# A mixture-of-experts tail in which gated rows are added onto the residual by DMA, and routing lists are built in another order

## What was changed

- The gates are no longer applied at the end. A second table matmul puts each slot's gate into `gsl`, and the eviction of an expert's result multiplies by it (ScalarE's per-partition scale).
- The residual `xN` (2 MB) is stored to `sum_scratch` as the experts begin. Each expert's indirect DMA adds its rows there (`compute_op=ALU.add`), by the token list `idt`, and waits for the one before; `idy` is gone.
- At the end 2 MB are loaded (two 128-token tiles on each of two queues), ScalarE squares, VectorE scales; VectorE's and TensorE's gated sums are gone.
- Lists for overflow blocks are built inside the branch (`o_lists`); ahead of the experts only the number of such blocks is made. The exponentials of the gates move ahead of ScalarE's conversions and copies in routing.
- Expert 1's rows are transposed after expert 0's gate matmuls, not before. The next expert's sigmoid stands ahead of the evictions.
- Two loads in the weight stream wait for other things (`xg` 0 in place of `hd` 3; the gates per slot in place of the gates).

```diff
-    idy, idt = sb("idy", [P, NBLK], U32), sb("idt", [P, NBLK], U32)
+    idt, gsl = sb("idt", [P, NBLK], U32), sb("gsl", [P, NBLK])
+    keep = sb("keep", [P, 48])
...
-    yd = nc.dram_tensor("y_scratch", [2 * T, D], F32, kind="Internal").ap()
+    od = nc.dram_tensor("sum_scratch", [T, D], F32, kind="Internal").ap()
...
-    Y = [at("Y", O_HL + 4096 * k, [4, 1024]) for k in range(2)]
-    LASTTILE = 3
-    gdg, fs2 = at("gdg", O_SCR, [2, 128]), at("fs2", O_SCR + 256, [1])
+    Y, Ysq = at("Y", O_HL, [4, 1024]), at("Ysq", O_HL + 4096, [4, 1024])
...
-        table(0, 64, Oty)
+        table(0, 32, Ot)
         for m in range(4, 8):
             token_major(m)
-        table(1, 16, Rty)
+        table(1, 64, Og)
...
         turn_x(0)
-        turn_x(1)
         half_mm(0, "g", 0)
         half_mm(0, "g", 1)
+        turn_x(1)
         for x in range(NEXP):
...
-        p.stage("final")
-        i = LASTTILE
-        ft = [ps.take(("ft", q), ("dve", "res", i)) for q in range(2)]
-        p.wait_ge(*done("act", "y", NEXP - 1, 1))
-        p.wait_ge(*done("sp", "past"))
-        p.wait_ge(*done("act", "past"))
-        p.wait_ge(*done("dve", "past"))
-        for q in range(2):
-            e.matmul(ft[q].t[:, :], ident, xN[:, i, q * 512:(q + 1) * 512], start=True, stop=False)
-        p.wait_ge(*done("dve", "gdiag"))
-        for k in range(2):
-            p.wait_ge(*done("dma", "ga", k, i))
-            for q in range(2):
-                ins = e.matmul(ft[q].t[:, :], gdg[:, k, :], Y[k][:, i, q * 512:(q + 1) * 512], start=False, stop=(k == 1))
-                if k:
-                    ins.then_inc(*p.inc("ft", q))
...
+        p.wait_ge(*done("dve", "ee"))
+        e.activation(ee, ee, ACT.Exp).then_inc(*p.inc("ee"))
+        e.activation(dd, dd, ACT.Exp).then_inc(*p.inc("dd"))
...
-        turn_x(1)
         for n in U_E["g", 0]:
             use(n)
+        turn_x(1)
+        p.wait_ge(*done("act", "xN", 7))
+        e.dma_start(od.rearrange("(i p) d -> p i d", p=P), xN[:, :, :]).then_inc(*p.land("od"))
+
+        def sigmoid(x):
+            p.wait_ge(*done("pe", "use", U_E["g", x][1]))
+            if x > 1:
+                p.wait_ge(*done("pe", "a", x - 2))
+            e.activation(ac[x % 2], ps["eg", x].t[:, :], ACT.Sigmoid).then_inc(*p.inc("sig", x))
+
+        sigmoid(0)
...
+            if x + 1 < NEXP:
+                sigmoid(x + 1)
             p.wait_ge(*done("pe", "use", U_E["d", x][1]))
             if x > 2:
                 p.wait_ge(*done("dma", "yb", x - 3))
+            p.wait_ge(*done("dve", "tab", 1))
             for q in range(2):
-                copy(yb[x % 3][:, q * 512:(q + 1) * 512], ps["ed", x, q].t[:, :], p.inc("y", x, q))
+                e.activation(yb[x % 3][:, q * 512:(q + 1) * 512], ps["ed", x, q].t[:, :], ACT.Copy,
+                             scale=gsl[:, x:x + 1]).then_inc(*p.inc("y", x, q))
...
-        for i in range(LASTTILE):
-            p.wait_ge(*done("dve", "f1", i))
-            e.activation(Y[0][:, i, :], xN[:, i, :], ACT.Square, accum_out=fs[:, i:i + 1]).then_inc(*p.inc("fsq", i))
+        for i in range(4):
+            p.wait_ge(*done("dma", "ga", i))
+            e.activation(Ysq[:, i, :], Y[:, i, :], ACT.Square, accum_out=fs[:, i:i + 1]).then_inc(*p.inc("fsq", i))
             p.wait_ge(*done("act", "fsq", i))
             rooted(i)
-        i = LASTTILE
-        for q in range(2):
-            p.wait_ge(*done("pe", "ft", 1))
-            e.activation(Y[0][:, i, q * 512:(q + 1) * 512], ps["ft", q].t[:, :], ACT.Square,
-                         accum_out=(fs[:, i:i + 1], fs2[:, :])[q]).then_inc(*p.inc("fsq", i, q))
-        p.wait_ge(*done("dve", "fsum"))
-        rooted(i)
...
-        TT(Oty[:, :, 0:32], O8, valt.unsqueeze(2).broadcast_to([P, 8, 32]), ALU.mult, "Ot")
-        TT(Oty[:, :, 32:64], O8, valy.unsqueeze(2).broadcast_to([P, 8, 32]), ALU.mult, "Oy")
+        TT(Ot, O8, valt.unsqueeze(2).broadcast_to([P, 8, 32]), ALU.mult, "Ot")
...
-        numbers("tt", 0, ps["tab", 0].t[:, 0:32], 0, idt)
+        t = ps["tab", 0].t[:, 0:32]
+        p.wait_ge(*done("pe", "tab", 0))
+        TS(tv[:, 0, :], t, 0.5, 4097.0, ALU.is_lt, ALU.mult)
+        p.wait_ge(*p.own())
+        e.scalar_tensor_tensor(out=tv[:, 1, :], in0=t, scalar=-1.0, in1=tv[:, 0, :], op0=ALU.add, op1=ALU.add).then_inc(
+            *p.inc("tab", 0))
+        p.wait_ge(*p.own())
+        copy(idt[:, 0:32], tv[:, 1, :], p.inc("idt"))
+        p.wait_ge(*done("act", "dd"))
+        e.tensor_reduce(pg, ee, AX.X, ALU.add).then_inc(*p.inc())
+        TS(gk[:, 0, :], dd, 1.0, None, ALU.add)
+        p.wait_ge(*p.own())
+        TT(pg, pg, gk[:, 0, :], ALU.mult)
+        p.wait_ge(*p.own())
+        e.reciprocal(gk[:, 0, :], pg).then_inc(*p.inc())
+        p.wait_ge(*p.own())
+        TT(gk[:, 1, :], gk[:, 0, :], dd, ALU.mult, "gk")
+        p.wait_ge(*p.own())
+        TT(Og8, O8, gk.rearrange("p k i -> p (k i)").unsqueeze(2).broadcast_to([P, 8, 32]), ALU.mult)
+        p.wait_ge(*p.own())
+        copy(Og[:, :, 0:32], Og8, p.inc())
+        p.wait_ge(*p.own())
+        TT(Og[:, :, 32:64], Og8, Og[:, :, 0:32].bitcast(F32), ALU.subtract, "R", 1)
         convert(U_E["g", 0][1])
-        numbers("ty", 0, ps["tab", 0].t[:, 32:64], 0, idy)
         TS(nov, cnt, 128.5, None, ALU.is_gt)
-        TS(q12, p12, 127.5, None, ALU.is_gt)
         for lim in (256.5, 384.5):
-            p.wait_ge(*p.own())
             TS(oi, cnt, lim, None, ALU.is_gt)
-            TS(u12, p12, lim - 1.0, None, ALU.is_gt)
             p.wait_ge(*p.own())
             TT(nov, nov, oi, ALU.add)
-            TT(q12, q12, u12, ALU.add)
+            p.wait_ge(*p.own())
+        e.tensor_reduce(ovf[:, 0:1], nov, AX.X, ALU.add).then_inc(*p.inc())
         p.wait_ge(*p.own())
-        p.wait_ge(*done("pool", "z32"))
-        e.tensor_tensor_scan(oi, nov, z32[:, :], 0.0, ALU.add, ALU.add).then_inc(*p.inc())
-        e.scalar_tensor_tensor(out=p12, in0=q12, scalar=-128.0, in1=p12, op0=ALU.mult, op1=ALU.add).then_inc(*p.inc())
-        TS(u12, q12, 0.5, None, ALU.is_gt)
+        copy(ovi[:, 8:9], ovf[0:1, 0:1], p.inc("ovi"))
...
+        gates_ = ps["tab", 1].t
+        p.wait_ge(*done("pe", "tab", 1))
+        copy(gsl[:, 0:32], gates_[:, 0:32], p.inc())
         p.wait_ge(*p.own())
...
-        copy(ovi[:, :], ovf[0:1, :], p.inc("ovi"))
-        numbers("tt", 1, ps["tab", 1].t[:, 0:7], 32, idt)
-        numbers("ty", 1, ps["tab", 1].t[:, 8:15], 32, idy)
-
-        def gates():
-            p.wait_ge(*done("act", "dd"))
...
-            TT(gk[:, 1, :], gk[:, 0, :], dd, ALU.mult, "gk")
-            p.wait_ge(*done("dve", "gk"))
-            for k in range(2):
-                ins = e.tensor_scalar(gdg[:, k, :], ident, gk[:, k, LASTTILE:LASTTILE + 1], None, ALU.mult)
-            ins.then_inc(*p.inc("gdiag"))
-
-
+        TT(gsl[:, 0:32], gsl[:, 0:32], gates_[:, 32:64], ALU.add, "tab", 1)
...
         p.wait_ge(*done("dma", "fg"))
-
-        def inverted(i):
+        for i in range(4):
             f = fs[:, 4 + i:5 + i]
             p.wait_ge(*done("act", "frt", i))
             e.reciprocal(f, f).then_inc(*p.inc("f2", i))
             p.wait_ge(*done("dve", "f2", i))
-            return f
-
-        def scaled(i):
-            f = inverted(i)
-            e.scalar_tensor_tensor(out=xN[:, i, :], in0=xN[:, i, :], scalar=f, in1=fgb, op0=ALU.mult,
-                                   op1=ALU.mult).then_inc(*p.inc("res", i))
-
-        for i in range(LASTTILE):
-            for k in range(2):
-                p.wait_ge(*done("dma", "ga", k, i))
-                if k:
-                    p.wait_ge(*done("dve", "f0", i))
-                e.scalar_tensor_tensor(out=xN[:, i, :], in0=Y[k][:, i, :], scalar=gk[:, k, i:i + 1], in1=xN[:, i, :],
-                                       op0=ALU.mult, op1=ALU.add).then_inc(*p.inc("f%d" % k, i))
-            if i:
-                scaled(i - 1)
-        i = LASTTILE
-        p.wait_ge(*done("act", "fsq", i, 1))
-        TT(fs[:, i:i + 1], fs[:, i:i + 1], fs2[:, :], ALU.add, "fsum")
-        scaled(i - 1)
-        f = inverted(i)
-        for q in range(2):
-            p.wait_ge(*done("pe", "ft", 1))
-            sl = slice(q * 512, (q + 1) * 512)
-            ins = e.scalar_tensor_tensor(out=xN[:, i, sl], in0=ps["ft", q].t[:, :], scalar=f, in1=fgb[:, sl], op0=ALU.mult,
-                                         op1=ALU.mult)
-        ins.then_inc(*p.inc("res", i))
-
+            e.scalar_tensor_tensor(out=Y[:, i, :], in0=Y[:, i, :], scalar=f, in1=fgb, op0=ALU.mult, op1=ALU.mult).then_inc(
+                *p.inc("res", i))
...
-            p.wait_ge(*done("dve", "idty", 0))
-            e.indirect_dma_start(out=yd[:, :], out_offset=bass.IndirectOffsetOnAxis(ap=idy[:, x:x + 1], axis=0),
-                                 in_=yb[x % 3], in_offset=None, bounds_check=2 * T - 1, oob_is_err=False).then_inc(
-                *p.land("yb%d" % (x % 3), "yb", x))
```

(163 more changed lines are left out.)

28 lines of the change are left out of this document (2 added, 26 removed).

## What the kernel has to compute

```python
def hierarchical_moe(h, rg_w, rg_b, re_w, re_b, w_gate, w_up, w_down):
    ...
    top_val, top_idx = lax.top_k(in_group, TOP_K)
    gate = p_grp * jax.nn.softmax(top_val, axis=-1)
    expert_id = grp[:, None] * EXPERTS_PER_GROUP + top_idx.astype(jnp.int32)
    ...
        return (jax.nn.silu(a) * u) @ w_down[e]        # a = xb @ w_gate[e], u = xb @ w_up[e]
    ...
    ys = ys * slot_gate[:, None].astype(ys.dtype)
    out = jnp.zeros((T, D), ys.dtype).at[slot_tok].add(ys)

def second_block(...):
    ...
        x = x + hierarchical_moe(h, ...)
    return rmsnorm_2(x, final_norm_g)
```

## The kernel as it stood

| | |
|---|---|
| time, median of 3 runs (lowest to highest) | 1761.8 us (1758.54 to 1763.59) |
| the profiled execution's own time, its span | 1763.35 us, 1761.5 us |
| TensorE matmul busy | 1674.0 us (95%) |
| VectorE, ScalarE, GpSimd busy | 68%, 50%, 6% |
| mean granted TensorE clock | 0.972 of full speed |
| chain that ended last | TensorE 86%, VectorE 7%, ScalarE 2%, DMA 2% |
| HBM read, written | 325.70 MB, 20.97 MB |

### Its profile

One profiled execution on the slowest core, in us unless ns is written; L12 is line 12 of the kernel. 1 busy time (PEld: TensorE's weight loads), 2 busy tenths in 40 slices (PEclk: granted clock), 3 DMA queues, 4 the chain that ended last, 5 costly groups with the idle time before them and its releaser, 6 DMA issues.

```text
span 1761.5 us, 19059 instructions
## 1 busy us (share of the span) xinstructions
PE 1674.0 (95%) x7798; PEld 1321.7 (75%) x7798; DVE 1206.4 (68%) x1376; ACT 876.1 (50%) x995; POOL 110.2 (6%) x139
## 2 busy tenths in 40 slices
PE   5999998989999999999999999799999999999994
PEld 2768875658988888888887667678888888888882
DVE  7545857776653434345497765589898989898983
ACT  6423234443342323232533124468878887878772
POOL 0000021000000000000000220100101010101000
PEclk9999998999999999999999989899999999999997
DMA  9106730012132222220221001379999999999983
GB/s 377 63 25 262 275 119 1 0 48 96 72 120 96 96 94 97 91 98 28 97 95 62 34 25 50 118 272 360 369 378 376 373 362 363 364 363 377 376 304 153
DMA packets 54524, 322.81 MB, mean 183 GB/s; under 512 B 12577, under 2 KB 13089, under 8 KB 17826
## 3 DMA queue, kind: packets, MB, share of 16 engines
q1 hardware_dynamic: 42480, 305.81, 46.2%
q0 software_dynamic: 9216, 8.42, 1.4%
q10 hardware_dynamic: 2738, 7.33, 1.1%
HBM read 325.70 MB, written 20.97 MB: 197 GB/s over the span
## 4 chain that ended last, share of the span: by engine, by line
PE 86%; DVE 7%; ACT 2%; DMA 2%; issue 1%; POOL 0%; SPq 0%; DVEq 0%; POOLq 0%; ACTq 0%
PE ps L530 33%; PE ps L1331 18%; PE ps L1358 10%; PE ps L709 3%; PE ps L685 2%; PE ps L1220 2%; PE ps L928 2%; PE ps L1317 2%; DVE scr L2326 2%; PE ps L742 1%; DVE wlo L2016 1%; PE ps L1060 1%; DMA xT<-in_x 1%; PE ps L665 1%; ACT whi L1419 1%
## 5 line engine op out<-in xcount | busy, mean ns | idle before, releaser
L2016 DVE TENSOR_TENSOR wlo<-raw,whi 128x2048 fp32r<-128x2048 f32 x268 | 606.3, 2282 | 166.8 <-ACT whi L1419 166.4
L1419 ACT ACTIVATE whi<-raw 128x2048 fp32r<-128x2048 f32 x268 | 508.5, 1914 | 202.1 <-PE ps L530 103.2
L530 PE MATMUL ps<-hH,whi 128*128 128x512 f32 x560 | 223.0, 398 | 0.0
L530 PE MATMUL ps<-hL,whi 128*128 128x512 f32 x560 | 221.1, 395 | 0.0
L530 PE MATMUL ps<-hH,wlo 128*128 128x512 f32 x560 | 221.1, 395 | 0.0
L1331 PE MATMUL ps<-whi,xH 128*128 128x512 f32 x512 | 204.2, 399 | 0.0
L1331 PE MATMUL ps<-whi,xL 128*128 128x512 f32 x512 | 201.1, 393 | 0.0
L1331 PE MATMUL ps<-wlo,xH 128*128 128x512 f32 x512 | 200.2, 391 | 0.0
L530 PEld LDWEIGHTS ps<-hH,wlo 128*128 128x128 f32 x560 | 105.0, 188 | 25.7
L530 PEld LDWEIGHTS ps<-hL,whi 128*128 128x128 f32 x560 | 105.1, 188 | 25.4 <-issue 0.5
L530 PEld LDWEIGHTS ps<-hH,whi 128*128 128x128 f32 x560 | 105.1, 188 | 25.3 <-issue 0.5
(11 more groups left out here) (498 smaller groups left out, 2786.8 us busy)
## 6 DMA issues: line engine op xcount, KB each, us to landing
raw<-in_experts SPq DMA_DIRECT2D x192, 1024.0 KB, 7.5
raw<-in_streamed SPq DMA_DIRECT2D x92, 1024.0 KB, 4.8
xT<-in_x SPq DMA_DIRECT2D x1, 2048.0 KB, 17.4
h_scratch<-hN ACTq DMA_DIRECT2D x4, 512.0 KB, 2.6
Y<-y_scratch SPq DMA_DIRECT2D x4, 512.0 KB, 7.8
Y<-y_scratch ACTq DMA_DIRECT2D x4, 512.0 KB, 8.1
out<-xN SPq DMA_DIRECT2D x4, 512.0 KB, 2.6
ctxT<-in_ctx SPq DMA_DIRECT2D x1, 1024.0 KB, 18.7
```

The source lines that it names most:

```text
L530: ins = e.matmul(o, l, r, start=(i == 0), stop=(i == len(prs) - 1))
L1419: e.activation(u.hi, u.raw, ACT.Copy).then_inc(*p.inc("hi", n, on="hi"))
L2016: e.tensor_tensor(u.lo, u.raw, u.hi.bitcast(F32), ALU.subtract).then_inc(*p.inc("lo", n, on="lo"))
```

## Measured

Change in run time: -0.67%.

The changed kernel takes 1750.14 us (median of 5 runs, 1745.2 to 1752.11), against 1761.8 us for the kernel before on the same chip: a ratio of 0.9933, 95% interval 0.9911 to 0.9956, so about 11.7 us less. The profiled execution has a span of 1748.9 us (1750.74 us by its own time); the span before was 1761.5 us.

What follows compares the result with a forecast made beforehand. The prediction took TensorE as the bound between routing and the last expert, with time to win only before and after the experts: 4.5 + 9.6 - 1.5 + 0.5 = 13 us off 1762, so 1749 us, range 1742 to 1759.

Steps and rivals of the forecast that it cites:

- The final part gains 9.6 us: After the last expert: half the bytes to load and no sums, so 12.5 us replace 22.1, a gain of 9.6 us.
- The start gains about 4.5 us: Before the experts: without overflow lists, expert 0's turn waits only for gathered rows, near 1142.5 instead of 1147.06; about 4.5 us.
- The 2 MB store of the residual falls into a ramp with room: At the experts' ramp: the residual's 2 MB store was expected to find room; no cost was charged for it.
- Adding costs 1.5 us more at the last expert: At the last expert: the adding scatter reads and writes its rows, charged at 1.5 us more.
- In the steady stretch TensorE is the bound, and moving work of the other engines gives nothing: Steady expert stretch: TensorE busy 100.00 of 100 us, so removing or moving other engines' work there gains nothing.
- The scaled eviction costs nothing: At each expert's eviction: not stated in the prediction, whose sum has no term for the scaling.
- The sigmoid gains 0.5 us at the last expert: At the last expert: the earlier sigmoid saves about 0.5 us.
- The adding DMAs could hold up the weights, 1 us per expert: During 32 experts: adding DMAs occupy queues, weights arrive late; 1 us each would give 1781 us; chance of slower 0.10.

## Looking back

### Why the prediction was right, and where not

The forecast was 1749 us from 13 us of gain; 1750.14 us and 11.7 us were measured. Two large terms came out near their size, one of them by a mechanism that was only half named, and the errors of the others nearly cancel.

**The main cause** is not one thing: the final part and the start of the experts gained 4.3 and 5.0 us net, and a shorter distance between experts 2.4 us. The largest single term is the final part. With half the bytes to load and no sums left to do, the time from the loads to the last scaling falls from 22.15 to 12.00 us, and putting the old final part back brought 22.00 us back. But of these 10.15 us, 5.83 are paid back elsewhere: 3.59 for the store that initialises the sum and 2.24 for adding at the last expert. That leaves 4.3 us (4.8 by the ratios with and without it). Nothing is paid back of the experts' earlier start, 5.03 us, nor of the shorter distance between them, 2.39 us. These five terms make -11.74 us.

Point by point:

- *The final part gains 9.6 us.* Right: 10.15. The tiles arrived in 4.76 us, as put; a tile took about 1.4 us, less than the 1.6 assumed.
- *The start gains about 4.5 us because the overflow lists leave TensorE's path, and the turn of expert 0's rows then waits for their gather alone, put near 1142.5.* The size was right: 5.03, and it is kept to the end. With the lists ahead of the experts again, expert 0's down matmuls came 7.1 us later and the kernel took 1755.89 us (ratio 0.9973 to the kernel before, where the change has 0.9933). The path was only half right. The prediction has the rows waiting for the lists; in the kernel before they landed at 1147.02, 9.32 us after the gather's issue, and no earlier than the overflow table was done (1146.95). That they would be there near 1142.5 was put without a reason. By the rows it came true because two weight loads that used to be issued behind the gather now come 2.4 us later, as it lands: the gather took 3.33 us, and the turn at 1142.61 stood right behind the gate table's matmuls. With the old order, an estimate from these rows, taking the lists away would have gained hardly anything; no run separates the two. Turning expert 1's rows later was needed too: they landed at 1149.01, behind expert 0's first gate matmul at 1145.99.
- *The 2 MB store of the residual falls into a ramp with room.* This step failed. The DMA share there, 0.46 from 1147 to 1166 us in the kernel before, is an average: single windows of 5 us there have from 0.02 to 0.89. In the 10 us after the store's issue expert 0's down and expert 1's up weights are loaded too, and with it the engines ran at 0.99 and 1.01. A down unit landed 10.82 us after its buffer was free, where the same load took 4.86 us before, and the time from expert 0's first gate matmul to its first down matmul grew by 3.59 us. With the store moved ahead of routing (and made from the input, so that the residual is left out) that time was 21.18 us, as before, and the kernel took 1746.28 us. The Trainium skill, "DMA: Bandwidth & Descriptors", section "Issuing engines are not separate DMA queues", says that transfers of all issuing engines run on the same 16 DMA engines and interleave; this trace agrees, since a store issued by ScalarE held up loads issued by SyncE.
- *Adding costs 1.5 us more at the last expert.* Mechanism right, size too small: 2.24 by the stretch. With rows written in place of added (their sum left out), the DMA took 2.57 us where it took 4.66.
- *In the steady stretch TensorE is the bound, and moving work of the other engines gives nothing.* This step failed. TensorE was 100.00 of 100 us busy, but a loop through the other engines was a little longer than its work: down matmuls, evictions, sigmoid and conversions on ScalarE, conversions on VectorE and last the low half of the next expert's activations, for which the next down matmuls waited about 0.06 us behind the transposes. The loop took 17.89 us per expert, TensorE's own work 17.83. Moving the sigmoid alone ahead of the evictions, in the kernel before, took 0.5 us out of the loop, the distance between experts from 17.89 to 17.83 us and the whole stretch from 551.59 to 548.85 us. The Trainium skill, "Perfetto Trace Analysis", section "Identifying the Most-Contended Engine", says that matmul busy time is not a good measure of how close one is to the roofline, since matmuls are pipelined; these traces agree, as 100% is shown at 17.83, 17.89 and 18.07 us per expert alike.
- *The scaled eviction costs nothing* was assumed without being said. Two evictions took 1.27 us in place of 1.09. With the sigmoid put back behind them the distance was 18.07 us, the stretch of the experts 557.30 us, 8.1 us more than in the change, and the kernel took 1755.86 us. The sigmoid's move is what makes the scaling at the eviction free. The Trainium skill, "ScalarE: Activation LUTs", section "What ACT_TABLE_LOAD costs", gives about 93 ns for each per-partition pointer operand; the 0.09 us per eviction here agree.
- *The sigmoid gains 0.5 us at the last expert.* Right for the sigmoid alone: moved in the kernel before, it took 0.51 and 0.50 us off the last two distances. In the change the scaling takes 0.18 to 0.19 of that back, so each is 0.32 us shorter (17.89 to 17.57, 14.96 to 14.65). That is the small part of its 2.39 us.
- *The adding DMAs could hold up the weights, 1 us per expert.* They did not: 17.83 us per expert with adding and without.

The errors nearly cancel: the unforeseen store (+3.6) and the dearer adding (+0.7) against the cheaper experts (about 1.9 beyond the 0.5) and half a microsecond more at either end. That the forecast lay within 1.2 us of the time is partly luck.

What stays open: the last expert's 24 down matmuls took 8.62 us in the profiled execution before and 7.14 in the one after, so the spans differ by 1.48 us more than the change explains. In other executions they took 5.77 to 8.63 us: 5.78 us both with the sigmoid put back and with it alone moved, and 8.63 with the rows written. The slow ones show matmuls 0.43 us apart and the others 0.23, TensorE's clock at its lower and its higher level. The mean granted clock of TensorE in these stretches was 0.64 of full speed at 8.62 and 8.63 us, 0.79 at 7.14 and 1.00 at 5.78, and the idle times of TensorE ahead of them, at the last expert's transposes, were alike (1.1 to 1.8 and 1.4 us). What decides how long the lower level holds there was not found, and no part of the gain is put down to it. Single executions differ ahead of the experts too: the first position matmul stood at 1126.38 to 1134.05 us in the eight traces. Times by ratio and by stretches also differ by some 3 us for single kernels (the sigmoid alone: 0.32%, 5.6 us, by ratio, 2.7 us by its stretch).

### What to carry to other kernels

An engine shown 100% busy can still be waiting a little in every iteration: measure the distance between equal instructions of two iterations, and look at what ends just ahead of the first matmul behind a transpose. Here the operation that it needs ended 0.06 us ahead in the kernels that it held, and 0.3 to 0.5 us ahead in those that it didn't; what was added to a chain that held, 0.18 us, was paid at every iteration.

Work that is moved from a final part into DMAs cost twice here, in the initial store and in the slower last write, and together that was more than half of its gain. Put such a store where the transfer engines are idle in the very microseconds after its issue, not on the average of a stage.

Lists for a case that the data at hand don't reach belong into that case's branch when TensorE waits for them. But when a wait is removed, look what else ended at the same time: here the gather landed within 0.1 us of the lists' table, and by the rows the weight loads behind it had to move as well.

### What was not expected of the hardware

- The gather of expert 0's rows took 9.32 us where two 1 MB weight loads were issued 1.3 and 1.7 us behind it, and 3.33 us where they were issued as it landed.
- An indirect DMA of an expert's rows took 4.66 us when it added them to HBM and 2.57 us when it wrote them, at the last expert; GpSimd's own part was 1.55 us in place of 0.97 us.
- 2 MB stored beside the weight loads took 11.3 us to land, and a 1 MB load beside it 10.82 us, where the same load took 4.86 us before and 4.75 us with the store moved away.
- A per-partition scale lengthened a 128x512 eviction by 0.09 us. With two of them per expert in a chain on the path, the stretch of the experts was 5.7 us longer than before (18.07 - 17.89 = 0.18 us, over 31 distances), until the sigmoid's 0.6 us was taken out of that chain.
